# Spreading rows of gates over features with one rounded product over 38 rows, and nine turns of the identity ahead of a phase's first product

## The chip, the core and the metric

The kernel runs on one core of one Trainium2 chip. A core has a matrix engine (TensorE; PE in the rows, its weight loads PEld), a vector engine (VectorE; DVE), a scalar engine (ScalarE; ACT), a general engine (GpSimd; POOL) and SyncE (SP), which issues most of the transfers. They share an on-chip memory of 128 partitions; TensorE writes into eight banks of accumulators (PSUM), which VectorE and ScalarE read. Each engine works through its own list of instructions in order and waits on counters (semaphores) that others raise. The metric is the device time of one execution in microseconds (us); less is better.

## The reference, cut to what matters

The program is a stack of layers over 512 positions with 1024 features. Two of its layers begin with a mixer, which projects the normed input (`proj = h @ w_in`), splits the columns into three sub-mixers, and runs them. The change is in the one with six heads of 64 features that is a gated delta rule:

```python
beta = jax.nn.sigmoid(b.astype(F32))
g = -jnp.exp(a_log.astype(F32)) * jax.nn.softplus(a.astype(F32) + dt_bias.astype(F32))
G = jnp.cumsum(g, axis=-1)                       # within chunks of 64 positions
rhs = jnp.concatenate([v * beta[..., None], kb * jnp.exp(G)[..., None]], axis=-1)
q_dec = q * jnp.exp(G)[..., None]
k_dec = k * jnp.exp(G[..., -1:] - G)[..., None]
last = jnp.exp(G[..., -1])
```

`beta`, `exp(G)` and `exp(G_last - G)` are one number for a head and a position: three rows of numbers for each of six heads. Each has to be multiplied with all 64 features of its head.

## The kernel before

A mixer has a first phase, "proj", and a second, "core". Between two phases all engines meet, and GpSimd clears the semaphores of the phase that has ended, one instruction each, before it goes on.

**proj** (`woven_phase`, line 1395 on). The 2400 or so columns of `w_in` are taken as eight groups of 384, each group as two halves of the 1024 input features: sixteen halves, h = 0 to 15. To get nearly fp32 from fast products, a number is kept as a rounded part (fp32r, "hi") and the rest ("lo"), and a product is done as lo·hi, hi·lo, hi·hi (lines 1555 to 1557). For each half, weights land in one of three buffers, ScalarE rounds them (L1454), VectorE takes the rest (L1475), and TensorE does 36 products of 128 rows over 512 positions: three blocks of features, f = 0, 1, 2, of twelve products each. It starts half h when its rest is there (`split`). VectorE moves a finished group out of PSUM (L2539).

Between these, each engine calls the mixer's own work (`dn_aside`), at places written out by hand by the half h and, on TensorE, after block f:

- features lie on partitions (two heads in 128), positions along the row. The three rows of gates of six heads lie on partitions 0 to 5: h = 4 and 6 on ScalarE (Exp, L1684 and L1689), h = 5 on VectorE (1/(1+exp(-b)), L1845 and 1846);
- `spread_out` (L1876) copies them over the features: a product of `head_rows` (6 rows by 384, ones where a head's features are) with `small[0:6, q, :]`, in plain fp32. In halves 11 to 13, for each pair p of heads, q = 0 (beta) and q = 1 (exp G) follow each other ((h, f) = (11, 0), (12, 1), (13, 0)), and q = 2 stands alone ((11, 1), (12, 2), (13, 1)). That is 9 products in a mixer, 18 in the program, in 3 pairs and 3 singles each time;
- VectorE's `expand` multiplies keys, values and queries with them (L1764 to L1774), which raises `made`; TensorE waits for some of these before the next spread. In half 9 TensorE sums squares over heads (L1896) after squares of ScalarE, and ScalarE takes the logarithm of the sums (L1699, `logged`), which frees the bank for the sum after the next.

**core** (`dn_core_phase`, L2112). ScalarE (L2376), VectorE (L2416) and GpSimd (L2183) each make two tiles of decay rows for one pair of heads (`own_1`, `own_0`, `own_2`). TensorE makes products of 64 by 64 from them: `differences(0)` and `(1)` (L2213), then for each pair `form` (L2203), with `differences(2)` behind the first, `first_level` (L2225), and `swap_halves` (L2233). VectorE limits the differences (L2423) and multiplies.

`turn_identity` (line 41) turns the identity matrix on TensorE n times into a bank that is not read; other phases begin with it.

## Time and profile before

| what | value |
|---|---|
| time, median of 3 runs | 2779.71 us (2776.44 to 2783.08) |
| the profiled execution's own time | 2776.74 us |
| its span, first to last instruction | 2774.9 us |
| mean granted clock of TensorE | 0.979 of full speed |
| busy: TensorE, VectorE, ScalarE, GpSimd | 95%, 57%, 43%, 11% of the span |

The span is what the trace covers; the execution's time has 1.84 us more, ahead of the first instruction and behind the last. The granted clock says at which of TensorE's two levels, 2.4 GHz (1.00) or 1.2 GHz (0.50), a stretch ran. A busy TensorE is not TensorE at its peak, since its matmuls are pipelined: the cost of a product is best read from the distance of starts. Mixer 0 has its proj from 14.8 to 183.2 us and its core to 303 us; mixer 1 lies some 703 us later.

### The profile page before, as it was taken

Reading aid. Unit: us, or ns where it says so; the run is one execution under the profiler, and the core shown is the slowest. Engines: PE = TensorE matmul, PEld = TensorE weight load, DVE = VectorE, ACT = ScalarE, POOL = GpSimd, SP = SyncE. Lnnn points to the kernel's source line nnn. Section 1 sums busy time; section 2 is a strip of 40 time slices with the busy share of each in tenths; the row PEclk is TensorE's granted clock in tenths of the full one; section 3 lists DMA queues with packets and bytes.
Section 4 is the critical chain, followed back from the end, with each engine's and each line's share of the span. In section 5 each row is a group of like instructions: output and inputs, shape, how many; then the busy total and the mean of one; then the engine's idle time right before and its main releaser. Section 6 shows DMA issues by size and latency. Waiting matters only on the chain. (4 is left out here: it accounts for less than half of the span.)

```text
span 2774.9 us, 55421 instructions
## 1 busy us (share of the span) xinstructions
PE 2632.4 (95%) x23093; PEld 2112.7 (76%) x23093; DVE 1573.4 (57%) x1945; ACT 1187.9 (43%) x1525; POOL 310.9 (11%) x356
## 2 busy tenths in 40 slices
PE   8999999999999988999999998998789999999998
PEld 7677778888777766888888887844678787788887
DVE  6747455244574655667766666467455555554462
ACT  5544343122464443555665554254224343432232
POOL 5022000000111401011111111021310000000002
PEclk9999999999999989999999999999999999999999
DMA  4200244333220022787778875312014252334341
GB/s 138 79 9 3 62 114 108 82 101 100 81 91 9 4 54 105 279 287 277 280 278 287 284 277 184 97 31 65 4 33 131 78 155 63 91 91 114 84 114 52
DMA packets 351896, 331.31 MB, mean 119 GB/s; under 512 B 17274, under 2 KB 269526, under 8 KB 351606
## 3 DMA queue, kind: packets, MB, share of 16 engines
q1 hardware_dynamic: 348101, 317.76, 36.9%
q0 software_dynamic: 3392, 11.14, 1.1%
q8 instruction: 123, 2.02, 0.3%
q14 instruction: 40, 0.32, 0.0%
q10 hardware_dynamic: 240, 0.07, 0.0%
HBM read 317.41 MB, written 11.53 MB: 119 GB/s over the span
## 5 line engine op out<-in xcount | busy, mean ns | idle before, releaser
L3109 DVE TENSOR_TENSOR experts_w_lo<-experts_raw,experts_w_hi 128x2048 fp32r<-128x2048 f32 (+1 forms) x81 | 167.8, 2079 | 77.3 <-ACT experts_w_hi L3065 75.7
L3109 DVE TENSOR_TENSOR experts_w_lo<-raw_in_act,experts_w_hi 128x2048 fp32r<-128x2048 f32 (+1 forms) x81 | 167.0, 2078 | 60.1 <-ACT experts_w_hi L3065 59.7
L3065 ACT ACTIVATE experts_w_hi<-raw_in_act 128x2048 fp32r<-128x2048 f32 (+1 forms) x81 | 139.7, 1745 | 50.8 <-DMA raw_in_act<-in_moe_up 45.2
L3278 PE MATMUL experts_psum<-experts_w_hi,experts_xg_lo 128*128 128x512 f32 x384 | 154.6, 403 | 5.5 <-DVE experts_w_lo L3109 4.3
L1555 PE MATMUL proj_psum<-keep_act_hi,proj_w_lo 128*128 128x512 f32 x360 | 152.2, 423 | 4.4 <-DVE proj_w_lo L1475 4.4
L3279 PE MATMUL experts_psum<-experts_w_lo,experts_xg_hi 128*128 128x512 f32 x384 | 150.4, 392 | 0.0
L3280 PE MATMUL experts_psum<-experts_w_hi,experts_xg_hi 128*128 128x512 f32 x384 | 150.2, 391 | 0.0
L3065 ACT ACTIVATE experts_w_hi<-experts_raw 128x2048 fp32r<-128x2048 f32 (+1 forms) x81 | 140.5, 1742 | 21.6 <-DMA experts_raw<-in_moe_gate 15.5
L1557 PE MATMUL proj_psum<-keep_act_hi,proj_w_hi 128*128 128x512 f32 x360 | 141.9, 394 | 0.0
L1556 PE MATMUL proj_psum<-keep_act_lo,proj_w_hi 128*128 128x512 f32 x360 | 141.5, 393 | 0.0
L831 PE MATMUL conv_ffn_psum<-keep_act_hi,conv_ffn_w_lo 128*128 128x512 f32 x336 | 132.0, 393 | 2.0 <-DVE conv_ffn_hid_lo L880 2.0
L831 PE MATMUL ffn_psum<-keep_act_hi,ffn_w_lo 128*128 128x512 f32 x336 | 131.2, 391 | 0.9 <-DVE ffn_hid_lo L880 0.9
L833 PE MATMUL conv_ffn_psum<-keep_act_hi,conv_ffn_w_hi 128*128 128x512 f32 x336 | 131.3, 391 | 0.0
L832 PE MATMUL conv_ffn_psum<-keep_act_lo,conv_ffn_w_hi 128*128 128x512 f32 x336 | 131.3, 391 | 0.0
L833 PE MATMUL ffn_psum<-keep_act_hi,ffn_w_hi 128*128 128x512 f32 x336 | 130.7, 389 | 0.0
L832 PE MATMUL ffn_psum<-keep_act_lo,ffn_w_hi 128*128 128x512 f32 x336 | 130.7, 389 | 0.0
L1555 PEld LDWEIGHTS proj_psum<-keep_act_hi,proj_w_lo 128*128 128x128 f32 x360 | 68.3, 190 | 36.6 <-issue 18.1
L664 ACT ACTIVATE ffn_w_hi<-ffn_raw 128x1024 fp32r<-128x1024 f32 (+1 forms) x59 | 64.3, 1134 | 70.4 <-PE ffn_psum L833 69.0
L664 ACT ACTIVATE conv_ffn_w_hi<-conv_ffn_raw 128x1024 fp32r<-128x1024 f32 (+1 forms) x59 | 64.1, 1134 | 63.4 <-PE conv_ffn_psum L833 63.1
L3278 PEld LDWEIGHTS experts_psum<-experts_w_hi,experts_xg_lo 128*128 128x128 f32 x384 | 72.4, 188 | 24.5 <-issue 5.8
L3280 PEld LDWEIGHTS experts_psum<-experts_w_hi,experts_xg_hi 128*128 128x128 f32 x384 | 72.5, 189 | 15.7
L3279 PEld LDWEIGHTS experts_psum<-experts_w_lo,experts_xg_hi 128*128 128x128 f32 x384 | 72.6, 189 | 13.8
(896 smaller groups left out, 6807.9 us busy)
## 6 DMA issues: line engine op xcount, KB each, us to landing
raw_in_act<-in_moe_gate SPq DMA_DIRECT2D x33, 1024.0 KB, 8.5
experts_raw<-in_moe_up SPq DMA_DIRECT2D x32, 1024.0 KB, 10.5
experts_raw<-in_moe_down SPq DMA_DIRECT2D x32, 768.0 KB, 10.1
raw_in_act<-in_moe_down SPq DMA_DIRECT2D x32, 768.0 KB, 7.0
conv_ffn_raw<-in_w_ffn_in SPq DMA_DIRECT2D x43, 512.0 KB, 5.0
experts_raw<-in_moe_gate SPq DMA_DIRECT2D x17, 1024.0 KB, 9.0
raw_in_act<-in_moe_up SPq DMA_DIRECT2D x16, 1024.0 KB
proj_raw<-in_w_in SPq DMA_DIRECT2D x18, 768.0 KB, 4.4
```

Of the source, the lines that this page charges most:

```text
L664: act.activation(jobs[j].view(w_hi[slot], q), raw_view(j, i, k, q), ACT.Copy).then_inc(rounded, 1)
L831: pe.matmul(out, lo[:, t, cols], x_hi, start=begin, stop=False)
L832: pe.matmul(out, hi[:, t, cols], x_lo, start=False, stop=False)
L833: last = pe.matmul(out, hi[:, t, cols], x_hi, start=False, stop=end)
L1555: pe.matmul(out, lo, m.act_hi[:, x, :], start=x == 0, stop=False)
L1556: pe.matmul(out, hi, m.act_lo[:, x, :], start=False, stop=False)
L1557: last = pe.matmul(out, hi, m.act_hi[:, x, :], start=False, stop=x == DT - 1)
L3065: act.activation(w_hi[v % 2][:, s], raw[ring][:, 0:n], ACT.Copy).then_inc(rounded, 1)
L3109: dve.tensor_tensor(w_lo[v % 2][:, s], raw[ring_of(2 * v + q)][:, 0:n], w_hi[v % 2][:, s].bitcast(F32), ALU.subtract).then_inc(split, 1)
L3278: pe.matmul(out, lhs[1][:, first + k, :], w_hi[slot][:, cols], start=begin and k == 0, stop=False)
L3279: pe.matmul(out, lhs[0][:, first + k, :], w_lo[slot][:, cols], start=False, stop=False)
L3280: last = pe.matmul(out, lhs[0][:, first + k, :], w_hi[slot][:, cols], start=False, stop=end and k == kt - 1)
```

## The change

- The three rows of gates are kept as a rounded part and a rest, both in one tile `spread_of`, which lies over the last three quarters of `fab`: the rounded part on partitions 0 to 5, the rest on 32 to 37, zeros between (a memset of GpSimd on partitions 0 to 63 once a mixer; VectorE waits for it before it moves the first group out). ScalarE rounds (`round_row`), VectorE subtracts (`rest_of_row`), each three times a mixer, on 6 partitions by 512.
- `head_rows` becomes fp32r and has its six rows a second time on partitions 32 to 37 (two copies of GpSimd in the setup). A spread is one fp32r product over 38 rows.
- Three semaphores more a mixer.
- Ahead of `differences(0)` in core, `turn_identity` with n = 9.

```diff
     def gpsimd(pool):
         n = 0
+        pool.memset(spread_of[0:HD, :, :].bitcast(F32), 0.0).then_inc(zeroed, 1)
...
+    def round_row(act, q, src, made_by, done):
+        act.wait_ge(done, made_by)
+        act.activation(spread_of[R, q, :], src[R, :], ACT.Copy).then_inc(row_high, 1)
+
+    def rest_of_row(dve, n, q, src):
+        dve.wait_ge(row_high, n)
+        dve.tensor_tensor(spread_of[LOW_ROWS, q, :], src[R, :], spread_of[R, q, :].bitcast(F32), ALU.subtract).then_inc(row_low, 1)
...
         if h == 4:
             act.wait_ge(g_dve, 4)
-            act.activation(small[R, 1, :], g[R, :], ACT.Exp).then_inc(g_act, 1)
+            act.activation(row[0][R, :], g[R, :], ACT.Exp).then_inc(g_act, 1)
+            round_row(act, 1, row[0], 6, g_act)
...
         if h == 6:
-            act.wait_ge(g_dve, 7)
-            act.activation(late[R, :], t2[R, :], ACT.Exp).then_inc(g_act, 1)
+            round_row(act, 0, row[1], 7, g_dve)
+            act.wait_ge(row_low, 1)
+            act.activation(row[0][R, :], t2[R, :], ACT.Exp).then_inc(g_act, 1)
+            round_row(act, 2, row[0], 7, g_act)
...
     def start(dve, group):
+        if group == 0:
+            dve.wait_ge(zeroed, 1)
...
-            gate_step(dve, 7, dve.reciprocal(small[R, 0, :], late[R, :]))
+            gate_step(dve, 7, dve.reciprocal(row[1][R, :], late[R, :]))
+            rest_of_row(dve, 1, 1, row[0])
             conv_of(dve, 1, (1,))
...
         if h == 7:
+            rest_of_row(dve, 2, 0, row[1])
+            rest_of_row(dve, 3, 2, row[0])
             conv_of(dve, 2, (1,))
...
     def spread_out(pe, p, q, bank):
-        pe.matmul(ps[:, bank, :], m.head_rows[0:6, p * P:(p + 1) * P], small[0:6, q, :], start=True, stop=True).then_inc(spread, 1)
+        pe.matmul(ps[:, bank, :], m.head_rows[0:38, p * P:(p + 1) * P], spread_of[0:38, q, :], start=True,
+                  stop=True).then_inc(spread, 1)
...
         if (h, f) == (11, 0):
-            pe.wait_ge(g_act, 7)
+            pe.wait_ge(row_low, 3)
...
+            turn_identity(m, pe, ps[:, 7, 0:P], 9)
             differences(0)
```

ScalarE in proj of mixer 0, halves 4 to 6; before, from the Exp of half 4 (`fab` is where the rows of gates lie):

```order
L1684 ACTIVATE mix_4_fab<-dn_2_kb 6x512 [waits g_dve_proj_5_32]
L1454 ACTIVATE proj_5_w_hi<-proj_2_raw 128x1536 [waits full_proj_5_13,landed1_proj_5_1]
L1643 ACTIVATE dn_1_cv<-mix_1_dn,keep_4_params 128x512 [waits taken_proj_5_14]
...
L1454 ACTIVATE proj_4_w_hi<-proj_3_raw 128x1536 [waits full_proj_5_13,landed2_proj_5_2]
L1689 ACTIVATE mix_4_fab<-dn_2_kb 6x512 [waits g_dve_proj_5_32]
L1648 ACT_TABLE_LOAD
```

and now (`proj_9_row` and `proj_10_row` are the two new tiles `row`):

```order
L1702 ACTIVATE proj_9_row<-dn_2_kb 6x512 [waits g_dve_proj_6_32]
L1676 ACTIVATE spread_of_222<-proj_9_row 6x512 [waits g_act_proj_6_31]
L1460 ACTIVATE proj_5_w_hi<-proj_2_raw 128x1536 [waits full_proj_6_13,landed1_proj_6_1]
L1653 ACTIVATE dn_1_cv<-mix_1_dn,keep_4_params 128x512 [waits taken_proj_6_14]
...
L1460 ACTIVATE proj_4_w_hi<-proj_3_raw 128x1536 [waits full_proj_6_13,landed2_proj_6_2]
L1676 ACTIVATE spread_of_222<-proj_10_row 6x512 [waits g_dve_proj_6_32]
L1709 ACTIVATE proj_9_row<-dn_2_kb 6x512 [waits row_low_proj_6_43]
L1676 ACTIVATE spread_of_222<-proj_9_row 6x512 [waits g_act_proj_6_31]
L1658 ACT_TABLE_LOAD
```

One copy stands between the Exp of half 4 and the weights' rounding, two more around the Exp of half 6, which also waits for VectorE's first subtraction.

VectorE in the same proj, from the reciprocal of half 5; before:

```order
L1846 RECIPROCAL mix_4_fab<-mix_4_fab 6x512 [waits g_dve_proj_5_32]
L1751 SCALAR_TENSOR_TENSOR dn_1_cv<-mix_1_dn,keep_4_params,dn_1_cv 128x511 [waits tap_proj_5_18,g_dve_proj_5_32]
...
L1475 TENSOR_TENSOR proj_6_w_lo<-proj_3_raw,proj_4_w_hi 128x1536 [waits rounded_proj_5_11]
...
L1475 TENSOR_TENSOR proj_7_w_lo<-early,proj_5_w_hi 128x1536 [waits rounded_proj_5_11]
L2539 TENSOR_TENSOR mix_1_dn<-proj_psum,proj_8_rstd 128x1536 [waits full_proj_5_13]
L1751 SCALAR_TENSOR_TENSOR dn_1_cv<-mix_1_dn,keep_4_params,dn_1_cv 128x511 [waits tap_proj_5_18] x3
```

and now, where the subtractions (L1680) stand:

```order
L1869 RECIPROCAL proj_10_row<-mix_4_fab 6x512 [waits g_dve_proj_6_32]
L1680 TENSOR_TENSOR spread_of_222<-proj_9_row,spread_of_222 6x512 [waits row_high_proj_6_42,g_dve_proj_6_32]
...
L1481 TENSOR_TENSOR proj_6_w_lo<-proj_3_raw,proj_4_w_hi 128x1536 [waits rounded_proj_6_11]
...
L1481 TENSOR_TENSOR proj_7_w_lo<-early,proj_5_w_hi 128x1536 [waits rounded_proj_6_11]
L2569 TENSOR_TENSOR mix_1_dn<-proj_psum,proj_8_rstd 128x1536 [waits full_proj_6_13]
L1680 TENSOR_TENSOR spread_of_222<-proj_10_row,spread_of_222 6x512 [waits row_high_proj_6_42]
L1680 TENSOR_TENSOR spread_of_222<-proj_9_row,spread_of_222 6x512 [waits row_high_proj_6_42]
```

The first is ahead of the rest of the weights of half 8, and so of the next group's eviction.

## Rows read from the trace of the kernel before

**Rows 1.** The page, part 1: busy time, share, instructions.

```profile
PE 2632.4 (95%) x23093; PEld 2112.7 (76%) x23093; DVE 1573.4 (57%) x1945; ACT 1187.9 (43%) x1525; POOL 310.9 (11%) x356
```

**Rows 2.** TensorE's waits, 15 to 184 us: in total, times, longest (us).

```profile
PE proj_psum L1555 <- DVE proj_w_lo L1475: 2.3, 2, 2.1
```

**Rows 3.** TensorE in time, half 11: start, us, what, xcount.

```profile
123.90 0.39 PE L1557 MATMUL proj_psum<-keep_act_hi,proj_w_hi 128*128 128x512 f32 x1
124.22 1.98 PE L1876 MATMUL proj_psum<-mix_fab,keep_head_rows 6*128 6x512 f32 x4
...
126.47 0.39 PE L1556 MATMUL proj_psum<-keep_act_lo,proj_w_hi 128*128 128x512 f32 x1
...
128.76 0.39 PE L1557 MATMUL proj_psum<-keep_act_hi,proj_w_hi 128*128 128x512 f32 x1
...
130.47 0.40 PE L1556 MATMUL proj_psum<-keep_act_lo,proj_w_hi 128*128 128x512 f32 x1
```

**Rows 4.** ScalarE in time, halves 5 to 9; in brackets idle time before, and releaser.

```profile
67.58 1.49 ACT L1454 ACTIVATE proj_w_hi<-proj_raw 128x1536 fp32r<-128x1536 f32 x1 [1.09 <-PE proj_psum L1557]
...
83.62 0.63 ACT L1689 ACTIVATE mix_fab<-dn_kb 6x512 f32<-6x512 f32 x1 [0.38 <-DVE mix_fab L1846]
...
94.70 1.95 ACT L1643 ACTIVATE dn_cv<-mix_dn,keep_params 128x512 f32<-128x512 f32 x3 [4.51 <-DVE mix_dn L2539]
...
102.46 1.26 ACT L1699 ACTIVATE dn_a_flat<-proj_psum,keep_eps 128x512 f32<-128x512 f32 x2
```

**Rows 5.** VectorE in time, the same proj.

```profile
85.61 1.75 DVE L1475 TENSOR_TENSOR proj_w_lo<-proj_raw,proj_w_hi 128x1536 fp32r<-128x1536 f32 x1
...
101.18 1.76 DVE L1475 TENSOR_TENSOR proj_w_lo<-proj_raw,proj_w_hi 128x1536 fp32r<-128x1536 f32 x1 [3.65 <-ACT proj_w_hi L1454]
...
126.17 0.69 DVE L1767 TENSOR_TENSOR mix_dn<-dn_cv,proj_psum 128x512 f32<-128x512 f32 x1
```

**Rows 6.** TensorE in time: first product of half 8, third head sum of half 9.

```profile
88.20 0.39 PE L1555 MATMUL proj_psum<-keep_act_hi,proj_w_lo 128*128 128x512 f32 x1
...
103.58 1.02 PE L1896 MATMUL proj_psum<-dn_a_flat,keep_pair_ones 128*128 128x512 f32 x2
```

**Rows 7.** Stretch of half 7: busy us (and count) of PE, PEld, DVE, ACT, POOL, clock.

```profile
79.69:83.10 3.41, 3.41 (x10) 2.63 (x9) 3.38 (x3) 3.19 (x4) 0.00 (x0) 0.50 0.63 218
```

**Rows 8.** Beginning of core in time: of mixer 0, then of mixer 1.

```profile
183.44 0.72 ACT L2376 ACTIVATE core_x<-dn_rhs_rows,dn_row_of_head 64x512 f32<-64x512 f32 x1 [0.29 <-PEq L67]
184.39 0.34 PE L2213 MATMUL core_psum<-core_x,dn_lhs_rows 64*64 64x64 f32 x4 [1.87 <-DVE core_xt L2416]
189.97 0.34 PE L2213 MATMUL core_psum<-core_x,dn_lhs_rows 64*64 64x64 f32 x4 [1.01 <-POOL core_xt L2183]
197.97 2.97 PE L2233 MATMUL core_psum<-core_nt,keep_eye 64*64 64x64 f32 x96
...
893.29 0.48 PE L2213 MATMUL core_psum<-core_x,dn_lhs_rows 64*64 64x64 f32 x4 [0.68 <-POOL core_xt L2183]
902.52 2.97 PE L2233 MATMUL core_psum<-core_nt,keep_eye 64*64 64x64 f32 x96
```

**Rows 9.** Two stretches at the beginning of core, as in the stretch above.

```profile
185.50:188.92 3.42, 3.42 (x99) 3.28 (x95) 2.06 (x3) 2.86 (x4) 2.09 (x2) 0.50 0.34 98
888.65:898.89 10.24, 9.56 (x257) 9.37 (x256) 5.96 (x9) 3.75 (x6) 5.60 (x4) 0.50 0.15 45
```

**Rows 10.** GpSimd's clears, 183 to 187 us: ns, first and last start, count.

```profile
L71 POOLq EVENT_SEMAPHORE_RANGE_CLEAR  x47: 37/38/38, 183.4 to 186.7; - x47
```

**Rows 11.** Turns of the identity at the beginning of two other phases, in time.

```profile
353.99 1.07 PE L44 MATMUL ffn_psum<-keep_ident 128*128 128x128 f32 x8 [1.73 <-PEq L67]
...
1086.94 4.09 PE L44 MATMUL experts_psum<-keep_ident 128*128 128x128 f32 x22 [2.06 <-PEq L67]
```

**Rows 12.** The second of these in stretches, columns as above.

```profile
1086.94:1090.03 3.09, 3.09 (x15) 3.09 (x16) 1.14 (x4) 0.00 (x0) 0.00 (x0) 0.50 0.36 115
1090.03:1092.58 2.55, 2.55 (x26) 2.55 (x24) 0.00 (x0) 0.07 (x1) 0.00 (x0) 1.00 1.05 407
```

More of the change, by code:

```diff
@@ L132, in setup_phase @@
     nc = m.nc
-    rows = row_params(m)
-    total = sum(len(names) * n for names, _, n, _, _ in rows)
+    params = row_params(m)
+    total = sum(len(names) * n for names, _, n, _, _ in params)
     stages = -(-total // P)
@@ L150, in setup_phase @@
         stage = ph.sb("stage", [P, stages, P])
-        xs = ph.sb("xs", [P, TT, D])
+        xs, rows = ph.sb("xs", [P, TT, D]), ph.sb("rows", [P, 3 * P])
         ps = ph.banks()
@@ L157, in setup_phase @@
         places, at = [], 0
-        for names, src, n, width, twice in rows:
+        for names, src, n, width, twice in params:
             for v, name in enumerate(names):
@@ L181, in _ @@
                                pattern=[[-1, P]], channel_multiplier=1).then_inc(const, 1)
-            make_early_masks(m, pool, masked)
+            make_early_masks(m, pool, rows, masked)
         @block.sync
@@ L907, in ffn_phase @@
     dense_phase(m, jobs, "ffn", norm_of(m, "norm2_0"), then)
+LOW_ROWS = slice(32, 38)
 def mask_buffers(m, persist):
@@ L918, in mask_buffers, with make_early_masks @@
     m.reset = persist.sb("reset", [P, T])
-    m.head_rows = persist.sb("head_rows", [P, 3 * P])
+    m.head_rows = persist.sb("head_rows", [P, 3 * P], F32R)
     m.causal = persist.sb("causal", [P, P])
-def make_early_masks(m, pool, done):
+def make_early_masks(m, pool, rows, done):
     pool.memset(m.reset[:, :], 1.0).then_inc(done, 1)
-    pool.memset(m.head_rows[:, :], 1.0).then_inc(done, 1)
+    pool.memset(rows[:, :], 1.0).then_inc(done, 1)
     pool.wait_ge(done, 2)
@@ L929, in make_early_masks @@
     for base, step, mult in ((0, 1, -HD), (HD - 1, -1, HD)):
-        pool.affine_select(out=m.head_rows[:, :], in_=m.head_rows[:, :], compare_op=ALU.is_ge, fill=0.0, base=base,
+        pool.affine_select(out=rows[:, :], in_=rows[:, :], compare_op=ALU.is_ge, fill=0.0, base=base,
                            pattern=[[step, 3 * P]], channel_multiplier=mult).then_inc(done, 1)
         pool.wait_ge(done, 4 if base == 0 else 5)
+    pool.tensor_copy(m.head_rows[:, :], rows[:, :]).then_inc(done, 1)
+    pool.wait_ge(done, 6)
+    pool.tensor_copy(m.head_rows[LOW_ROWS, :], rows[0:6, :]).then_inc(done, 1)
 def make_masks(m, pool, done):
@@ L1576, in dn_aside @@
     F = slice(HD, HD + 6)
-    small, late = fab[:, 1:4], fab[:, 3]
+    late = fab[:, 3]
+    row = [ph.sb(f"row{q}", [P, T]) for q in range(2)]
+    spread_of = mix["spread_of"]
     ea = ph.sb("ea", [P, 1])
@@ L1588, in dn_aside @@
     f_act, f_dve, gated = (ph.sem(n) for n in ("f_act", "f_dve", "gated"))
+    zeroed, row_high, row_low = (ph.sem(n) for n in ("zeroed", "row_high", "row_low"))
     masks_done = ph.sem("masks_done") if l == 0 else None
@@ L2514, in mixer @@
         xp = mix.sb("xp", [P, 2, T])
+        fab_at = -(-m.nc.sbuf_base // 32) * 32
         fab = mix.sb("fab", [P, 4, T])
+        spread_of = m.nc.alloc_sbuf_tensor_at(m.name("spread_of"), [P, 3, T], F32R, offset=fab_at + T * 4)
         r = Rule()
@@ L2556, in groups @@
                                                               (1932, fxp[:, 3:6]), (1152, dn[:, 9:12]), (2316, fxp[:, 6:9]))]
-            mix_tiles = dict(dn=dn, fxp=fxp, xp=xp, fab=fab)
+            mix_tiles = dict(dn=dn, fxp=fxp, xp=xp, fab=fab, spread_of=spread_of)
             woven_phase(m, "proj", groups, norm_of(m, f"norm1_{l}", full=cv[:, 0:8]),
```

## The prediction

> **What bounds the kernel now.** I read the page first, then the waits and the order in time of TensorE around the places that the change touches, and then the rows of the other engines there. TensorE is busy for 95% of the span, VectorE for 57%, ScalarE for 43%, GpSimd for 11% [rows 1]. In proj of mixer 0 TensorE waits noticeably only for the rests of weights, 2.3 us in two waits [rows 2]; one of them is long and stands ahead of half 7, before anything that the change touches. Everywhere else in halves 11 to 13, where the spreads are, it goes from one product to the next. So time that a spread gives back on TensorE is time of the program, if nothing that TensorE waits for there is late. The beginning of core is another matter: there TensorE itself waits, for VectorE's and then for GpSimd's tiles [rows 8].
>
> **The spreads, what they cost.** The distance of starts is the price, since the ends of matmuls overlap. From the second to the last product behind the pair there are ten products in 128.76 - 126.47 = 2.29 us, 0.229 each. Around the pair, from the start of the product ahead (123.90) to the start of the second behind (126.47), lie 2.57 us, of which two ordinary products explain 0.458: the pair costs 2.11. Around the single that follows lie 130.47 - 128.76 = 1.71 us: the single costs 1.25 [rows 3]. The pair shows four records, two for a product, so a plain fp32 product is done in two. Three pairs and three singles make 3 x 2.11 + 3 x 1.25 = 10.1 us a mixer.
>
> **What they will cost.** The trace has no fp32r product over 38 rows. From below: an fp32r product over 128 rows and the same 512 columns takes 0.229, and fewer rows don't shorten the stream of columns. From above: one record of the present spread, four of which take 1.98 us, 0.50 each [rows 3]. I take 0.229, because the operands are then of the same kind as the neighbours', and the weights are loaded ahead as theirs are. Nine of these are 2.1 us, so a mixer saves 10.1 - 2.1 = 8.0 us, and both 16.0; at the upper bound 18 x 0.27 = 4.9 less. A start of a spread now stands 0.32 behind that of the product ahead, 0.1 more than usual [rows 3]; if such a gap ahead, and one like it behind, stay at the twelve places, that is another 2.4 less.
>
> **Does something new wait there?** After the pair of (11, 0) TensorE will reach (11, 1) at 124.22 + 2 x 0.229 + 12 x 0.229 = 127.4. It needs VectorE's second product of that pair of heads, which starts at 126.17 because of a wait for ScalarE that the change doesn't move, and takes 0.69 [rows 5]: it is done at 126.9, 0.5 us ahead. The later places have VectorE's chain start sooner with the sooner spread, and have more air. The waits on ScalarE's copies (kept, flogged) count from the end of a half, and halves keep their length up to them. So the whole 16.0 should come through.
>
> **The rows' rounding.** ScalarE gets one copy in half 4 and two in half 6, each like the Exp on 6 by 512 at 0.63 [rows 4]. The first fits into 1.09 us in which ScalarE waits for TensorE [rows 4]: nothing. The other two, with the wait for VectorE's first subtraction, make ScalarE some 1.4 us late, and it then idles 4.51 us for an eviction [rows 4]: nothing by themselves. VectorE's subtractions are like any of its operations over 512 columns, 0.69 [rows 5]. The first stands ahead of the weights of half 8: these are done at 85.61 + 1.75 = 87.36 now, at 88.0 then, and TensorE wants them at 88.20 [rows 5, 6]. That fits only because half 7 ran a stretch at 1.2 GHz [rows 7]; without it the full 0.7 is on the path. The same 0.7 delays the eviction for which ScalarE idles, and from 94.70 on ScalarE has no gap (taps, silu, squares, rounding, table) up to the first logarithm, 102.46 to about 103.1. TensorE's third head sum, at 103.58, waits for it [rows 4, 6]: with 0.7 more, it starts at about 103.9. I take 0.3 a mixer, 0 to 0.7: 0.6 in all. The two subtractions of half 7 fall ahead of a rest of weights for which VectorE waits 3.65 us [rows 5]: nothing. GpSimd's memset and the two copies in the setup lie on an engine that is busy 11% of the time, long before their readers; if the memset had no cover, it would cost what 64 by 1536 take, about three times a VectorE operation over 512 columns, 2 us a mixer, as an estimate.
>
> **The clears.** Core's tiles on GpSimd start when it has cleared the semaphores of proj: 47 clears from 183.4 to 186.7, 0.072 each [rows 10]. Three more are 0.2 us, and TensorE waits for these tiles, 1.01 us in mixer 0 and 0.68 in mixer 1 [rows 8]: 0.4 us in all, on the path.
>
> **The nine turns.** TensorE stands idle 1.87 us ahead of core's first product [rows 8], and the clock then falls: 3.42 us at 1.2 GHz in mixer 0 and 10.24 us in mixer 1 [rows 9]. The turns start where the other engines start, about 183.45; eight took 1.07 [rows 11], so nine end at about 184.6 and hold the first product up by 0.2 at most, which the later wait for GpSimd covers. What the clock is worth is read between the mixers. From `differences(2)`, which GpSimd releases, to `swap_halves` it is 197.97 - 189.97 = 8.00 us at full clock in mixer 0, and 902.52 - 893.29 = 9.23 in mixer 1, which is still slow there [rows 8]. In mixer 0 the slow stretch ends ahead of GpSimd's tiles [rows 8, 9], so it costs nothing now. Holding the clock is thus worth 0 and 1.2 us. Do turns hold it? At 1086.94 nothing but turns ran, at 1.2 GHz, and behind 3.09 us of them the clock was at 2.4 [rows 11, 12]. The Trainium skill, "TensorE: Matmul & The Clock Gate", Part 4: PE-mode transpose, says otherwise: transposes do not count as busy time for the clock in the same way, and full clock does not engage for them. By that rule the turns would hold nothing and the 1.2 us would stay; the row at 1090.03 speaks against it, and where they differ the measurement decides. I take 1.2.
>
> **The sum.** -16.0 + 0.6 + 0.4 - 1.2 = -16.2 us, against the profiled execution's own 2776.74: 2760.5. That execution lies 3.0 under the median of the runs, 2779.71, from which the sum gives 2763.5. I forecast the middle, 2762.
>
> **Rivals.**
> - *The turns hold nothing.* The gap ahead of core is filled only in its second half, and small products follow. The sum is then -15.0: 2763 from the middle of the two bases (2778.2).
> - *A dearer product.* 38 rows reach into a second block of rows, and the trace has no such shape. At 0.50 a spread, 4.9 us stay: -11.3, 2767.
> - *A wait for VectorE takes the place.* TensorE comes sooner to the waits on `made`, with 0.5 us of air at the first. If VectorE comes 1.0 us later after a spread than I take it to, at each of six such waits in a mixer, 0.5 of it is left beyond the air: 12 x 0.5 = 6 us are lost, -10.2, 2768.
> - *The change doesn't do what it says.* The product over 38 rows is still done in two records; 16.0 are gone, and 1.0 - 1.2 remain: 2778. Against it: every fp32r product of proj takes one.
> - *Slower.* One mechanism: the 38 rows are taken as two separate groups with a load and a pass of their own, each at the price of a plain one now. The mean spread costs 1.12 now; the other terms add to -0.2, so it decides at about 1.14 a spread; at two present ones, 2.2, the program takes 18 x 1.1 = 20 us more, 2798. Nothing in the trace points there.
>
> **Chances and range.** The sum as it stands 0.48, turns that hold nothing 0.27, a dearer product 0.13, a wait for VectorE 0.06, no effect 0.04, slower 0.02. A measurement of this kernel can tell about 0.2%, 5.6 us, from no change. The first four are faster by more than that: 0.94; the fifth is the same, 0.04; the last 0.02. The runs of before lie 6.6 us apart. The low end takes the lowest of them, 2776.4, with the sum's best (no wait for the logarithm, -16.8), and 4 us for stretches at 1.2 GHz that fall elsewhere: 2755.5. The high end takes the dearer product with the gaps kept (-16.2 + 4.9 + 2.4 = -8.9) from the middle of the bases: 2769. That leaves out the no-effect and the slower case and some of the third.
>
> **What would show it.** The distance of starts around a pair falls from 2.57 to about 0.92 and around a single from 1.71 to 0.69, with one record a product; proj of a mixer ends about 7.7 us sooner after its beginning. The third head sum of half 9 starts up to 0.7 later after the second. GpSimd's first tile of core starts 0.2 later after the meeting. The clock stays at 1.00 through the first 10 us of both cores, and in mixer 1 the distance from `differences(2)` to `swap_halves` comes to 8.0. The forecast is wrong if a spread keeps two records, if TensorE's waits in halves 11 to 13 add up to more than 1 us, or if a slow stretch moves from core into the dense halves, where the clock costs most.

## The result

The changed kernel takes 2776.43 us, the median of 16 executions (2761.04 to 2781.50); the kernel before, beside it, 2782.32 (16 executions, 2776.16 to 2795.75). The ratio is 0.9962, with a 95% interval of 0.9947 to 0.9976: faster by 0.4%, clear of noise, which is 6 us in the medians where 16 were forecast, and the median lies 7 us above the upper end of the range.

Both kernels have executions in which TensorE runs nearly the whole scan of the second block at 1.2 GHz, which the mean granted clock of an execution tells: of the twelve profiled executions of kernels of this length, the four at 0.970 to 0.974 have it and the eight at 0.977 to 0.982 do not. The others are divided at 0.9755; for the 12 of 118 at 0.975 or 0.976 this is an assumption. All executions of the two kernels for which a clock is known, those of the runs below included:

| kernel | executions | all, mean | scan at 2.4 GHz | scan at 1.2 GHz |
|---|---|---|---|---|
| before | 90 | 2784.7 | 41: 2778.4 (2772.7 to 2784.6) | 49: 2789.9 (2782.6 to 2796.9) |
| changed | 28 | 2772.8 | 15: 2767.5 (2761.0 to 2772.7) | 13: 2778.9 (2776.2 to 2783.0) |
| difference | | -11.9 +- 2.7 | -10.8 +- 1.7 | -11.1 +- 1.4 |

Within each group the change is worth 11 us, 0.4%. The first 16 executions of the changed kernel hold nine with the scan at 1.2 GHz and the next 12 four, so its median moves with the mix. The profiled execution of the changed kernel has it (2781.50, clock 0.971); the profiled one of before, 2776.74, does not.

### The profile page after: what moved, and what is told of

Same layout as the page of the kernel before. It is cut to its first block and busy times, and to the rows that moved or that the text cites. A ratio compares the mean times of both kernels' runs of the same rounds, so it can differ in the third digit from the quotient of the medians.

```text
span 2779.7 us, 55442 instructions
## 1 busy us (share of the span) xinstructions
PE 2637.1 (95%) x23093; PEld 2124.7 (76%) x23093; DVE 1578.5 (57%) x1951; ACT 1191.8 (43%) x1531; POOL 316.9 (11%) x360
## 6 DMA issues: line engine op xcount, KB each, us to landing
experts_raw<-in_moe_down SPq DMA_DIRECT2D x32, 768.0 KB, 11.6
```

## The profile after

The page, part 1, of the changed kernel (the same columns as [rows 1]):

```profile
PE 2637.1 (95%) x23093; PEld 2124.7 (76%) x23093; DVE 1578.5 (57%) x1951; ACT 1191.8 (43%) x1531; POOL 316.9 (11%) x360
```

Exactly as many loads and products as before, 23093: the 18 records that the spreads lose (36 become 18) come back as 18 turns. This will matter below.

**Half 11 of the changed kernel, TensorE in time**, the place of [rows 3]:

```profile
125.23 0.39 PE L1563 MATMUL proj_psum<-keep_act_hi,proj_w_hi 128*128 128x512 f32 x1
125.55 0.73 PE L1902 MATMUL proj_psum<-spread_of,keep_head_rows 38*128 38x512 f32 x2
126.21 0.50 PE L1561 MATMUL proj_psum<-keep_act_hi,proj_w_lo 128*128 128x512 f32 x1
126.55 0.40 PE L1562 MATMUL proj_psum<-keep_act_lo,proj_w_hi 128*128 128x512 f32 x1
...
128.83 0.39 PE L1563 MATMUL proj_psum<-keep_act_hi,proj_w_hi 128*128 128x512 f32 x1
129.15 0.50 PE L1902 MATMUL proj_psum<-spread_of,keep_head_rows 38*128 38x512 f32 x1
129.58 0.50 PE L1561 MATMUL proj_psum<-keep_act_hi,proj_w_lo 128*128 128x512 f32 x1
129.91 0.39 PE L1562 MATMUL proj_psum<-keep_act_lo,proj_w_hi 128*128 128x512 f32 x1
```

One record a product, as forecast, and no wait of TensorE over 0.2 us in halves 11 to 13. But from the start of the product ahead to that of the second behind lie 126.55 - 125.23 = 1.32 us around the pair and 129.91 - 128.83 = 1.08 around the single, not 0.92 and 0.69. A pair costs 0.23 more than a single, as much as an ordinary product; the other 0.39 are a break at each place, whether one spread stands there or two. By the starts it is spread over the place: around the single 0.32, 0.43 and 0.33 us from start to start, around the pair 0.32, 0.34, 0.32 and 0.34, where ordinary products follow each other at 0.23. All twelve places of the two mixers show these numbers to 0.01.

**The waits that the roundings were to bring.** TensorE's first product of half 8, first in the changed kernel, then in an execution of before in which half 7 ran at 2.4 GHz throughout (in [rows 7] it did not):

```profile
89.02 0.47 PE L1561 MATMUL proj_psum<-keep_act_hi,proj_w_lo 128*128 128x512 f32 x1 [1.46 <-DVE proj_w_lo L1481]
```

```profile
88.49 0.47 PE L1555 MATMUL proj_psum<-keep_act_hi,proj_w_lo 128*128 128x512 f32 x1 [0.79 <-DVE proj_w_lo L1475]
```

The wait for the rest of weights grew from 0.79 to 1.46 us, by the one subtraction that stands ahead of it. In the executions of changed kernels in which half 7 has its stretch at 1.2 GHz, as in [rows 7], there is no wait at this place. ScalarE's part comes on top: from the start of TensorE's second head sum to that of its third it is 3.96 us in the changed kernel, 3.93 in the execution of before with half 7 at 2.4 GHz and 3.63 in that of [rows 6]. Together that is 0.7 us a mixer where half 7 runs at 2.4 GHz in either kernel, and 0.3 where it has the stretch in both.

**The beginning of core.** GpSimd's first tile, TensorE's turns, its first product and the one that waits for GpSimd, then the two stretches at 1.2 GHz (mixer 0, mixer 1; columns as in [rows 9]):

```profile
182.63 1.56 POOL L2210 TENSOR_SCALAR core_x<-dn_rhs_rows,dn_row_of_head 64x512 f32<-64x512 f32 x1 [106.26 <-issue]
```

```profile
179.09 1.17 PE L44 MATMUL core_psum<-keep_ident 128*128 128x128 f32 x9 [0.95 <-PEq L67]
180.19 0.34 PE L2240 MATMUL core_psum<-core_x,dn_lhs_rows 64*64 64x64 f32 x4
...
185.79 0.34 PE L2240 MATMUL core_psum<-core_x,dn_lhs_rows 64*64 64x64 f32 x4 [2.53 <-POOL core_xt L2210]
```

```profile
187.20:190.58 3.38, 3.38 (x113) 3.38 (x105) 3.29 (x5) 0.63 (x1) 1.28 (x1) 0.50 0.00 0
886.90:890.26 3.36, 3.36 (x108) 3.36 (x107) 2.73 (x4) 0.63 (x1) 1.48 (x2) 0.51 0.02 5
```

The clock still falls once in each core, later than in [rows 9], 1.0 to 1.4 us behind the end of the wait of some 2.5 us for GpSimd; in mixer 1 a stretch of 3.4 us stands where it was 10.24.

**Where the gain goes.** Starts of the same work in three profiled executions, us; the last column is another execution of before, of e1 below. Experts, chunks, scan and merge are later phases that the change does not touch:

| start of | before | changed | before, scan at 1.2 GHz |
|---|---|---|---|
| proj, mixer 0 | 14.9 | 15.3 | 15.3 |
| first product of core, mixer 0 | 184.4 | 180.2 | 185.2 |
| proj, mixer 1 | 719.2 | 716.5 | 723.4 |
| first product of core, mixer 1 | 887.8 | 880.4 | 892.4 |
| experts | 1086.9 | 1081.1 | 1090.7 |
| chunks, second block | 1941.9 | 1936.9 | 1946.5 |
| scan, second block | 2042.6 | 2034.8 | 2045.0 |
| merge | 2069.6 | 2072.8 | 2083.2 |

From the start of proj to core's first product a mixer is 4.6 to 5.1 us shorter. Up to the scan the changed kernel is 7.8 us ahead of the first execution of before and 10.2 ahead of the other. From its first product to the merge the scan takes 27.0 us in the first, 38.1 and 38.2 in the other two. TensorE in the scan of before, then of the changed kernel (columns: length, busy and count, clock, share of DMA, GB/s):

```profile
2042.50:2062.50 20.00, 19.24 (x483) 1.00 0.10 29
```

```profile
2034.70:2037.20 2.50, 2.30 (x51) 1.00 0.43 122
2037.20:2078.10 40.90, 38.40 (x541) 0.50 0.13 36
```

and of the kernel before in its other execution:

```profile
2044.00:2047.00 3.00, 2.04 (x48) 1.00 0.23 65
2047.00:2087.00 40.00, 37.39 (x541) 0.50 0.10 29
```

The same phase, none of whose instructions the change touches, at either clock, in either kernel.

## The experiments

**e1: the kernel before again**, for the clock of its executions.

> The kernel before, unchanged, so that each of its executions shows its granted clock. Theory A: the stretch of 41 us at 1.2 GHz that the profiled execution of the changed kernel shows in the scan of the second block comes and goes in either kernel, at about 12 us a time. Then the executions of before fall into two groups: about 2776 to 2783 us at a mean clock of 0.977 and more, and about 2785 to 2796 us at 0.973 and less; the two kernels, compared within a group, differ by 11 to 12 us. Rival B: the change brings the stretch about, by moving all that follows. Then every execution of before is at 0.977 or more, and times between 2776 and 2796 have no tie to the clock.

Measured: 12 executions, five at 2776.2 to 2781.8 us (clock 0.976 to 0.983) and seven at 2789.3 to 2795.8 (0.970 to 0.974), none between; the profiled one, 2791.43, shows the 41 us at 1.2 GHz given above. The 29 executions of before beside it spread over the same range, without a gap: between 2783 and 2785 us there are some of either clock. Theory A holds: the scan at 1.2 GHz belongs to both kernels. Nor do the counts show that the change makes it more frequent, 13 of 28 against 49 of 90.

**e2: without the nine turns.**

```
-            turn_identity(m, pe, ps[:, 7, 0:P], 9)
             differences(0)
```

> The changed kernel without the nine turns ahead of core's first product. If the turns hold the clock in part, as the rows of the changed kernel suggest (3.41 us at 1.2 GHz in mixer 1 where it was 10.24), the long stretch at the beginning of core of mixer 1 is back and that core loses about 1.2 us; the program's mean is 1 us higher than the changed kernel's 2774, which the spread of the executions hides. Rival: the turns do not hold anything, the stretches are where they are by chance, and the beginnings of both cores look the same with and without them. A third possibility, that the turns cost more than they bring, would show as a first product of core that starts over 0.5 us sooner after the meeting and a mean 1 us or more lower.

Measured: 2867.0 us, 6 executions, ratio to before 1.0288 (1.0264 to 1.0312). None of the three expectations had it. The beginnings of core are as the first one said (10.24 us at 1.2 GHz in both), which is 1 us. Most of the rest, 86 us, comes in the loop over the experts: each of its last seven turns takes 83 to 85 us instead of 71.7. TensorE's waits there (us in total, times, longest), in the changed kernel and without the turns:

```profile
PE experts_psum L3340 <- DMA experts_raw<-y_rows: 6.1, 1, 6.1
```

```profile
PE experts_psum L3307 <- DVE experts_w_lo L3138: 32.1, 6, 5.5
PE experts_psum L3308 <- issue: 24.7, 7, 4.1
PE experts_psum L3307 <- issue: 5.8, 1, 5.8
```

These waits are 63 us. Seven times TensorE stands for up to 4.1 us where the profile shows nothing it waits for. The page's part 3 has it: the queue that brings instructions, in the changed kernel and without the turns (packets, MB, share):

```profile
q8 instruction: 123, 2.02, 0.3%
```

```profile
q8 instruction: 186, 3.05, 0.4%
```

These are 63 packets more, nine in each of seven turns of the loop; in time they lie at 1182.6, 1188.5, 1192.9, 1205.9 and so on through the loop, where the changed kernel has none between 1170.9 and 1692.8. Without the turns TensorE's code behind them stands 36 instructions earlier (18 loads, 18 products), and the loop, 1720 recorded instructions of TensorE a turn, no longer stays loaded. The Trainium skill, "Runtime: NRT & Kernel Launch", section Instruction fetch mechanics, says that an engine's instructions are fetched in blocks of 16 KiB, that TensorE's store holds 128 KiB of them, and that a taken branch to code outside the loaded window must wait for the fetch. The trace agrees with the size of the blocks: 1.03 MB in 63 packets are 16.4 KB each. That nine of them a turn are more than the store holds is an estimate from that page's figure; no run here shows the store's size.

The clock adds to the waits. It falls once in each turn, with them, for 10 to 14 us. The loop's turns in the changed kernel, then without the turns of the identity (columns: length, TensorE's busy time and count, clock, share of DMA, GB/s):

```profile
1173.00:1690.00 517.00, 510.61 (x6015) 1.00 0.78 278
```

```profile
1177.00:1700.00 523.00, 460.41 (x5147) 0.92 0.69 241
```

A mean of 0.92 over 523 us is some 84 us at 1.2 GHz.

**e3: pairs over 64 rows, singles over 128.**

```
-        pe.matmul(ps[:, bank, :], m.head_rows[0:38, ...], spread_of[0:38, q, :], start=True,
+        K = P if q == 2 else HD
+        pe.matmul(ps[:, bank, :], m.head_rows[0:K, ...], spread_of[0:K, q, :], start=True,
...
```

What is left out sets the added rows to zero.

> The changed kernel with the products of the pairs over 64 rows (26 more of zeros) and those of the singles over all 128 rows (90 more of zeros). In the changed kernel a pair of spreads takes 1.31 us from the start of the product ahead to that of the second behind, a single 1.08, where 0.92 and 0.69 were forecast. Theory: the break of about 0.4 us at each place comes from the smaller number of rows. Then the single at 128 rows falls to about 0.69 and the pair at 64 rows stays at 1.31; six singles give back 2.3 us. Rival: the break has nothing to do with the rows (a product behind other work, whose weights are not loaded ahead); then both stay, 1.31 and 1.08.

Half 11 of this kernel:

```profile
124.39 0.39 PE L1563 MATMUL proj_psum<-keep_act_hi,proj_w_hi 128*128 128x512 f32 x1
124.71 0.73 PE L1904 MATMUL proj_psum<-spread_of,keep_head_rows 64*128 64x512 f32 x2
125.37 0.50 PE L1561 MATMUL proj_psum<-keep_act_hi,proj_w_lo 128*128 128x512 f32 x1
125.70 0.40 PE L1562 MATMUL proj_psum<-keep_act_lo,proj_w_hi 128*128 128x512 f32 x1
...
127.99 0.39 PE L1563 MATMUL proj_psum<-keep_act_hi,proj_w_hi 128*128 128x512 f32 x1
128.22 0.39 PE L1904 MATMUL proj_psum<-spread_of,keep_head_rows 128*128 128x512 f32 x1
128.44 0.39 PE L1561 MATMUL proj_psum<-keep_act_hi,proj_w_lo 128*128 128x512 f32 x1
128.67 0.39 PE L1562 MATMUL proj_psum<-keep_act_lo,proj_w_hi 128*128 128x512 f32 x1
```

The single over 128 rows takes its place in the row of products as one of them, 128.67 - 127.99 = 0.68 us; the pair over 64 rows stays at 1.31. The break is that of the number of rows: the same tiles and the same place, with 128 rows instead of 38, have none. Why fewer rows among products of 128 cost it, no run shows. The program: 2771.84 us, mean 2764.3 with the scan at 2.4 GHz (6 executions) and 2777.4 with it at 1.2 (6), 3.2 and 1.5 under the changed kernel's groups, where 2.3 were expected.

**e4: six products ahead of the scan**, to hold the clock.

```
+            if not r.decayed:
+                for _ in range(6):
+                    pe.matmul(ps[:, 7, 0:3 * P], m.head_rows[:, 0:P], m.head_rows[:, :], start=True, stop=True)
             for c in range(NCH):
```

> The changed kernel with six fp32r products of 128 rows by 384 columns, of a constant into a bank that nothing reads, ahead of the first product of the second block's scan: about 1 us of TensorE work at most in the path. Theory A: where the clock falls as the scan begins, it stays at 1.2 GHz to the scan's end. If the six products keep it up, nearly all executions are at a clock of 0.977 or more, none shows the stretch of 41 us, and the median is 2765 to 2770 us instead of 2776. Rival: the clock falls for reasons that these products do not touch; the executions keep their two groups and the median is 2776 to 2778.

Measured: 2769.25 us, 12 executions, 9 of them at a clock of 0.979 and more (2763.0 to 2771.7) and 3 at 0.972 to 0.975 (2776.9 to 2781.6). Better than the changed kernel's 15 of 28, and the median is in the range expected for theory A, but 9 of 12 are not nearly all; by these counts alone it could be chance. Its profiled scan took 26.9 us at a clock of 1.00.

**e5: all spreads over 128 rows.** Two tiles of their own, and the two temporary rows in `fab`.

```
-    row = [ph.sb(f"row{q}", [P, T]) for q in range(2)]
-    spread_of = mix["spread_of"]
+    row = [fab[:, 1], fab[:, 2]]
+    spread_of = [ph.sb(f"spread_of{q}", [P, T], F32R) for q in range(2)] + [mix["spread_of"]]
...
+        pe.matmul(ps[:, bank, :], m.head_rows[:, p * P:(p + 1) * P], spread_of[q][:, :], start=True,
```

> The changed kernel with all spreads over 128 rows: three tiles of their own of 128 rows, zeros beside the two sets of six rows, and the two temporary rows moved into fab. The run before it showed a single over 128 rows at 0.68 us between the starts around it and a pair over 64 rows at 1.31, as over 38. If the break belongs to the number of rows, pairs fall to about 0.92 and singles stay at 0.68 to 0.69; twelve places at 0.39 are 4.7 us less than the changed kernel, 2769 in the mean instead of 2774, and 2757 to 2765 in executions without the long stretch at 1.2 GHz. Rival: a pair keeps a break of its own (two products into two banks); then it stays near 1.3, and the gain is that of the singles alone, 2.3 us.

The pair in half 11 of this kernel:

```profile
125.32 0.39 PE L1563 MATMUL proj_psum<-keep_act_hi,proj_w_hi 128*128 128x512 f32 x1
125.55 0.62 PE L1903 MATMUL proj_psum<-proj_spread_of,keep_head_rows 128*128 128x512 f32 x2
126.00 0.39 PE L1561 MATMUL proj_psum<-keep_act_hi,proj_w_lo 128*128 128x512 f32 x1
126.22 0.39 PE L1562 MATMUL proj_psum<-keep_act_lo,proj_w_hi 128*128 128x512 f32 x1
```

0.90 us around the pair, 0.68 around the single: the forecast's prices of the spread, with 128 rows instead of 38. The program's median, 2774.52, tells little, because 9 of its 12 executions have the scan at 1.2 GHz: 2762.3 in the mean of the three others, 2776.4 in that of the nine, 5.2 and 2.5 under the changed kernel's groups, 4.7 expected. The mean of all, 2772.9, is not the 2769 expected, for the same reason.

**e6: eighteen empty instructions in place of the turns.**

> The changed kernel with eighteen instructions of TensorE that do nothing in place of the nine turns (a turn is a load and a product), so that what follows stands where it stands in the changed kernel, and no work holds the clock. Leaving the turns out altogether gave 2867 us, and the page of that run shows 186 packets of instructions where the changed kernel has 123: the loop over the experts, eight times through, loads its code anew in every turn. Theory: the turns' place in the code is what counts there, not their work. Then this run has 123 packets and 2762 to 2785 us, and the beginnings of core as without turns: first product 2.14 us behind proj's last, 21.2 to 22.8 us to core's second level. Rival: the turns' work is what counts; then 186 packets or not, it stays near 2867.

Measured: 2862.70 us and 186 packets. It does not decide: the eighteen left no record, and loads and products are 23075 each as in e2. Whether they moved the code behind them is not shown; by e9, which puts the question again, they did not.

**e7: the turns alone**, in the kernel before.

> The kernel before with the nine turns ahead of core's first product in both mixers and nothing else. Theory: the turns themselves are worth a few tenths of a microsecond in a core, so the time is within the executions of before, 2773 to 2797, and TensorE's code behind them stands 36 instructions later. The loop over the experts has 1720 instructions a turn in the trace; 36 fewer ahead of it than in the kernel before made it load its code anew; with 36 more it should still fit, 123 packets of instructions, as an estimate. Rival: any change of place makes the loop load its code; then 186 packets and some 90 us more, about 2870.

Measured: one execution, 2769.29 us at a clock of 0.981, 123 packets. The loop still fits, as expected. The time is below all 90 executions of before, though, which was not expected: it is 0.5 us ahead of before when the experts begin, and its phase of chunks, which no edit touches, takes 92.9 us instead of 100.7. e10 follows this.

**e8: the clock held in the wait too.** e5, with eight products of 256 columns at the end of the chunks and eight at the beginning of the scan.

```
+            pe.wait_ge(w_kept, pairs - 1)
+            hold(m, pe, ps[:, 0, 2 * P:4 * P], 8)
...
+            hold(m, pe, ps[:, 7, 0:2 * P], 8)
             for c in range(NCH):
```

> All spreads over 128 rows, and sixteen fp32r products of 128 rows by 256 columns of a constant around the beginning of the second block's scan: eight at the end of the phase before, where TensorE waits 1.07 us, and eight ahead of the scan's first product, some 0.9 us each time at full clock. Six larger ones at the scan's beginning alone left 9 of 12 executions at a clock of 0.979 or more, where the changed kernel had 5 of 16 there. If the clock is held better by filling the wait too, at least 11 of 12 executions are at 0.977 or more, and the median is 2760 to 2765 us. Rival: the fall comes from the work ahead of these places or inside the scan; then about as many executions as with the six products show the stretch, and the median is no better than 2766.

The end of the chunks, the two groups of products and the beginning of the scan, then the scan's clock:

```profile
2024.17 1.15 PE L1171 MATMUL chunk_psum<-recur_kkb,chunk_xt 64*64 64x64 f32 x31
2025.24 1.21 PE L50 MATMUL chunk_psum<-keep_head_rows 128*128 128x256 f32 x8
2026.75 1.19 PE L50 MATMUL scan_psum<-keep_head_rows 128*128 128x256 f32 x8 [0.30 <-PEq L73]
2027.87 0.79 PE L1283 MATMUL scan_psum<-recur_v_tok,recur_kd_tok 64*64 64x64 f32 x13
```

```profile
2027.90:2054.80 26.90, 23.12 (x578) 1.00 0.08 22
```

Measured: 2765.86 us, 9 executions, all at 0.976 to 0.981, 2762.6 to 2771.3; ratio to before 0.9934 (0.9912 to 0.9955). By the clock no execution has the scan at 1.2 GHz. With the six of e11, which have the same products, that is 15 of 15, against 15 of 28 of the changed kernel: it can be held off. The median lies 0.9 us above the range expected. The mean, 2766.2, is 4 above e5's three executions with the scan at 2.4 GHz, but these three spread over 11 us, so what the products cost is not shown.

**e9: the turns moved into the setup**, eighteen there and none in core.

> The changed kernel with its eighteen turns moved out of the two cores into the setup, where TensorE waits for data: as many instructions ahead of the experts' loop as in the changed kernel, and no work that holds the clock in core. (The eighteen instructions that were to do this before left no record at all: the kernel had 18 loads and 18 products fewer than the changed one, as without turns, so they did not move the code.) Place in the code: 123 packets of instructions, and a mean within 2 us of the changed kernel's. Work in core: if it is what kept the program from 2867 us, this run is near 2867 too. The turns' own worth then shows in the beginnings of core: 2.14 us to the first product and 21.2 to 22.8 us to the second level, a mean of about 22.2 against 21.8 with turns.

Measured: 123 packets, 2771.09 us (12 executions, mean 2771.1); the changed kernel beside it (e12) 2768.55 (12, mean 2771.4). So it is the place of the code that the turns keep, and not their work, which is worth the 90 us: taken out and put elsewhere they cost nothing, taken out alone 90. With the scan at 2.4 GHz e9 is at 2765.4, at 1.2 at 2776.9, both 2 us under the changed kernel: no worth of the turns' own work can be told from the times.

**e10: the kernel before, shifted.** Eighteen turns in the setup and nothing else.

```
             pe.wait_ge(const, 7)
+            turn_identity(m, pe, ps[:, 0, 0:P], 18)
             for t in range(TT):
```

> The kernel before with eighteen turns in the setup alone, in a stretch in which TensorE waits for data: nothing changes but that all its code behind them stands 36 instructions later. The kernel before with turns in core was at 2769.3 us at a clock of 0.981, where executions of before at that clock take 2775 to 2777, and it gained 6 to 7 us in the second block's phase of chunks, where TensorE's waits that nothing else explains fell from 12.3 to 5.4 us. Theory: these waits are for its own code, and where the blocks of code begin decides how much of them lies beside other waits. Then this kernel gains the same 6 us, a mean of 2779 against 2785, and its chunk phase is as short. Rival: it was a matter of that one execution or of the turns' work in core; then 2785.

TensorE's waits in the chunks for which no releaser is seen, in the kernel before and in e10 (the costliest lines; us in total, times, longest):

```profile
PE chunk_psum L1052 <- issue: 5.3, 3, 1.8
PE chunk_psum L1131 <- issue: 2.4, 3, 1.9
PE chunk_psum L1133 <- issue: 1.9, 5, 0.6
...
PE chunk_psum L1150 <- issue: 1.4, 2, 0.8
PE chunk_psum L1083 <- issue: 1.3, 3, 0.6
```

```profile
PE chunk_psum L1134 <- issue: 1.7, 4, 0.6
PE chunk_psum L1077 <- issue: 1.7, 3, 0.7
...
PE chunk_psum L1132 <- issue: 0.8, 3, 0.4
PE chunk_psum L1116 <- issue: 0.7, 2, 0.4
```

These lines add up to 12.3 us in the one and 4.9 in the other, and the chunks take 93.8 us instead of 100.7. In twelve profiled executions the three kernels with 36 instructions more ahead take 92.9 to 93.9 us there, the nine others 96.1 to 100.7. The program: mean 2779.7 against 2783.3 of before beside it; 2773.6 and 2785.9 in the two groups, 3.5 to 5 under before, where 6 were expected. The ratio, 0.9989 (0.9969 to 1.0010), does not show it, because the mix of the two groups makes its interval wide.

The trace also shows what these waits are for. All of them over 0.3 us, 16 in the kernel before and 8 in e10, end 1.2 to 1.8 us behind the landing of a packet of 16 KB on the instruction queue; most such packets are 3.5 to 5 us apart there. So these waits are for code.

**e11: everything together**, e8 with eighteen turns in the setup.

> The version with all spreads over 128 rows and the scan's clock held, and eighteen turns in the setup as well, so that the chunk phase's code stands where it stood in the kernel that gained there. If both gains add, a median of 2758 to 2762 us, against 2765.9 without the turns in the setup, and no execution under a clock of 0.976. Rival: the chunk phase's gain does not come with the place of the code; then 2764 to 2767.

Measured: 2759.0 us, 6 executions, 2755.8 to 2765.4 at clocks of 0.978 to 0.982; ratio to before 0.9915 (0.9891 to 0.9939). Chunks 93.9 us, scan 26.9. The two gains add, and it is the fastest version of this study, 9.5 us under the median of the changed kernel beside it.

**e12: the changed kernel again**, beside e9 to e11.

> The changed kernel, unchanged, on the same chip as the other three. Its executions should again fall into those with the long stretch at 1.2 GHz in the scan (2772 to 2782 us) and those without (2761 to 2770), and their mean should be 11 us under that of before, group by group.

Measured: 2768.55 us, ratio to before 0.9961 (0.9941 to 0.9980); 8 executions at 2763.8 to 2770.9 (0.977 to 0.981), 4 at 2776.9 to 2783.0 (0.970 to 0.974). Within 1 us of what was expected of both groups, with another mix than the first 16; their means are 10 us under those of before beside it, 11 expected.

## Why the prediction was wrong

The direction was right, and the mean of the executions with the scan at 2.4 GHz, 2767.5, lies in the range. Two steps failed.

- **The price of a spread** (the step "I take 0.229, because the operands are then of the same kind as the neighbours', and the weights are loaded ahead as theirs are"). A second spread does add only 0.23, as a pair against a single shows, but the neighbours have 128 rows, and each of the twelve places keeps a break of 0.39 us. Measured over ordinary products: 0.86 a pair, 0.62 a single, 0.49 a spread, which is the upper bound of 0.50. A mixer saves 3 x (2.57 - 1.32) + 3 x (1.71 - 1.08) = 5.6 us, not 8.0; both 11.3, not 16.0. So proj of a mixer ends 4.8 to 5.3 us sooner after its beginning, not 7.7. The text saw the gap ahead of a spread in [rows 3], put it down to the kind of the operands, and allowed 2.4 for it at the upper end; it is 4.7. The rival of a dearer product named this size, -11.3, and gave it 0.13; that is luck, as its mechanism, a product that is dearer each time, is not what the runs show.
- **The base.** The sum was made against 2776.74 and 2779.71, as if these executions told what the kernel takes. The profiled one has the scan at 2.4 GHz, and two of the three runs lie where only such executions do (2783.08 lies where both are found); half of all executions of before have it at 1.2 and take 11.6 us more. The median of a kernel with two such groups moves by several microseconds with their mix, and no term of the forecast was about the phase in which they part: the range had 4 us for stretches at 1.2 GHz that fall elsewhere at its low end, and nothing for them at its upper end. It named "a slow stretch moves from core into the dense halves"; the place was neither.

The other steps:

- *No new wait at `made`*: right. All twelve places show the same starts, and the 128-row spread of e3 stands at the place of (11, 1) with no wait at all.
- *The roundings*, 0.3 a mixer, 0 to 0.7: right in mechanism and range. Where half 7 runs at 2.4 GHz throughout, the wait for the rest of weights has 0.67 more, as the text said; where it does not, 0.3 are left, by the logarithm.
- *The clears*, 0.2 a mixer: right. GpSimd's first tile starts 4.76 us behind the start of TensorE's last product of proj, 4.58 before.
- *The turns*, 0 in mixer 0 and -1.2 in mixer 1: right in sign, too large. From `differences(2)` to `swap_halves` mixer 1 takes 8.39 us (9.23 before), mixer 0 8.27 (8.00). In all fourteen profiled executions there are 28 core phases, 16 with turns and 12 without. From `differences(2)` to `swap_halves` they take 8.50 us with turns and 8.95 without, each in the mean of values that spread over 1.5 us, and the first product starts 0.18 later with turns; the clock stands at 1.2 GHz for 2.8 us of the beginning with turns, 8.5 without. The sign that the prediction named, a clock of 1.00 through the first 10 us of both cores, did not come. By the rule that the prediction weighed, the Trainium skill's "TensorE: Matmul & The Clock Gate", Part 4: PE-mode transpose, transposes would hold nothing. The 28 core phases do not agree with it; the row at 1090.03 that spoke against it was the better guide. What else the turns do, keeping the code of the experts' loop where it stays loaded, the trace of before does not show, and as the change keeps the count of instructions, it is not in the result.

By the terms as measured: -11.3 for the spreads; 0.6 to 1.4 for the roundings; -0.5 for clears and turns together, from the start of proj's last product to `swap_halves`, 16.34 us in the 14 core phases with both and 16.58 in the six with neither, a difference within their spread. That is -10.4 to -11.2; the groups show -10.8 and -11.1.

## What to carry to other kernels

In this kernel a product was as cheap as its neighbours only with their number of rows too: padding the 38 rows with zeros to 128 cost nothing on TensorE and took the break away. Before a forecast of half a percent, look whether the executions at hand fall into groups by granted clock, and compare within them. Adding or taking away instructions ahead of a long loop moves its code, so a control for "this work is not needed" must keep the count, and the packets of instructions on the page are to be read beside the times.

## What the runs showed of the hardware that was not expected

- One fp32r product over 38 or 64 rows among products over 128 costs TensorE a break of 0.39 us, and two that follow each other have one break, not two; over 128 rows there is none (e3, e5).
- The second block's scan of small products keeps to its end the clock that it has 3 us behind its start: 27.0 us at 2.4 GHz, 38.1 to 39.1 at 1.2, in the same code. In the execution shown of the changed kernel, as in that of before, it begins at 2.4 GHz and falls within these 3 us. Sixteen products around its beginning hold the fall off (e8, e11); what brings it about is not shown.
- A loop of 1720 recorded instructions of TensorE runs without loading code in one place and loads nine blocks a turn, at 12.3 us, waits and lower clock together, when it stands 36 instructions earlier (e2); in straight code, a shift by 36 in the other direction saved 5 to 7 us of a phase of small products, whose waits for code end 1.2 to 1.8 us behind the landing of a block (e10).
